# A transformer layer on eight cores: the bias of branch A read as 32 shifted rows of 160 and reversed in two halves

### What is the reference?

```python
def window_rel_bias(rel_bias):
    j = jnp.arange(CHUNK)[:, None]          # CHUNK = 64
    m = jnp.arange(A_WIN)[None, :]          # A_WIN = 128
    rel = m - (A_WIN_CHUNKS - 1) * CHUNK - j
    b = rel_bias[t5_bucket(rel)]
    b = jnp.transpose(b, (2, 0, 1)).astype(jnp.float32)
    return b.reshape(A_KV_HEADS, A_GROUP, CHUNK, A_WIN)

scores = jnp.einsum('bnqkgd,bnmkd->bnkgqm', q, kb) * (A_HEAD_DIM ** -0.5)
scores = jnp.where(valid, scores + window_rel_bias(rel_bias)[None, None], NEG)
```

### Which lines change?

`hank` has 32 partitions in place of 64, and each row has 160 values in place of 128. Query `j` needs the vector shifted by `63 - j`; shifts 0 to 31 are in the first 128 columns of the 32 rows, shifts 32 to 63 in the last 128. TensorE takes the two halves with one reversing matrix each, and so runs four products in place of two. The mask row goes with the second one. The reversing matrix is read by three transfers in place of one.

```diff
+SHIFTS = 32
+SPAN = WIN + CHUNK - SHIFTS
...
-        hank = sb("hank", [CHUNK + 1, A_HEADS, WIN], att)
-        flips = sb("flips", [CHUNK + 1, CHUNK], att)
+        hank = sb("hank", [SHIFTS + 1, A_HEADS, SPAN], att)
+        flips = sb("flips", [SHIFTS + 1, 2, CHUNK], att)
...
-        N_TABLES = 16 * 3
+        N_TABLES = 16 * 5
...
-            pool.dma_start(hank[0:CHUNK, :, :], bass.AP(scratch.tensor, 0, [[1, CHUNK], [REL, A_HEADS], [1, WIN]])).then_inc(hankel_in, 16)
+            pool.dma_start(hank[0:SHIFTS, :, :], bass.AP(scratch.tensor, 0, [[1, SHIFTS], [REL, A_HEADS], [1, SPAN]])).then_inc(hankel_in, 16)
...
-            act.dma_start(flips[:], flip).then_inc(tables_in, 16)
-            act.dma_start(hank[CHUNK:CHUNK + 1, :, :], mask_a).then_inc(tables_in, 16)
+            for far in range(2):
+                act.dma_start(flips[0:SHIFTS, far, :], flip[far * SHIFTS:(far + 1) * SHIFTS, :]).then_inc(tables_in, 16)
+            act.dma_start(flips[SHIFTS:SHIFTS + 1, 1, :], flip[CHUNK:CHUNK + 1, :]).then_inc(tables_in, 16)
+            act.dma_start(hank[SHIFTS:SHIFTS + 1, :, SPAN - WIN:SPAN], mask_a).then_inc(tables_in, 16)
...
-                mm(bank[3][par * T:(par + 1) * T, :], flips[:], hank[:, par * A_GROUP:(par + 1) * A_GROUP, :], start=True, stop=False,
-                   skip_group_check=True)
+                heads, rows_ = slice(par * A_GROUP, (par + 1) * A_GROUP), slice(par * T, (par + 1) * T)
+                mm(bank[3][rows_, :], flips[0:SHIFTS, 0, :], hank[0:SHIFTS, heads, 0:WIN], start=True, stop=False, skip_group_check=True)
+                mm(bank[3][rows_, :], flips[:, 1, :], hank[:, heads, SPAN - WIN:SPAN], start=False, stop=False, skip_group_check=True)
```

### What did one profiled run look like?

The page is one execution under the profiler, slowest core; times in us unless marked ns, Lnnn a source line. Parts: engine busy times, 40 slices in busy tenths (PEclk is TensorE's granted clock), DMA queues, the critical chain, the costliest instruction groups (busy, mean ns, idle before and its releaser), DMA issues.

```text
span 265.6 us, 2245 instructions; the slowest of 8 cores (263.3 to 265.6 us)
## 1 busy us (share of the span) xinstructions
PE 205.6 (77%) x867; PEld 76.0 (29%) x867; DVE 86.6 (33%) x184; ACT 50.9 (19%) x96; POOL 4.1 (2%) x15
## 2 busy tenths in 40 slices
PE   0995699999999899998519494797595785666585
PEld 0332233443234335562102131231121122211125
DVE  0248999230416758990161202100100020010005
ACT  1472132341652143120200002300000010000000
POOL 2100010000000000000000000000000000000000
PEclk9999599999999999998877979598979999999999
DMA  6999999999999999999999999999999999999961
GB/s 208 285 344 337 341 346 271 372 327 347 348 326 343 331 337 332 339 344 337 343 339 337 339 345 344 329 343 328 332 352 334 348 326 332 341 345 342 338 233 56
DMA packets 13725, 85.93 MB, mean 323 GB/s; under 512 B 1638, under 2 KB 2318, under 8 KB 5137
## 3 DMA queue, kind: packets, MB, share of 16 engines
q1 hardware_dynamic: 13252, 85.27, 94.7%
q0 software_dynamic: 112, 0.27, 0.7%
q10 hardware_dynamic: 350, 0.25, 0.4%
HBM read 85.50 MB, written 0.27 MB: 323 GB/s over the span
## 4 chain that ended last, share of the span: by engine, by line
DMA 48%; PE 39%; DVE 6%; ACT 3%; issue 1%; SPq 1%; DVEq 0%; ACTq 0%
PE bank L737 14%; DMA ring<-w_ffn_gate 12%; DMA ring<-w_down 12%; DMA ring<-w_ffn_up 11%; DMA ring<-w_br 11%; PE bank L778 3%; PE bank L777 3%; PE bank L748 3%; PE bank L776 2%; DMA V<-in_rows 2%; DVE u L560 2%; PE bank L819 2%; PE bank L820 2%; PE bank L874 1%; PE bank L744 1%; PE bank L930 1%
## 5 line engine op out<-in xcount | busy, mean ns | idle before, releaser
L737 PE MATMUL bank<-ring,u 128*64 128x512 f32 (+2 forms) x288 | 70.4, 607 | 19.1 <-DMA ring<-w_ffn_up 10.2
L534 DVE CUSTOM_DVE_ANT_0 junk<-ring,csilu,lane 128x1024 f32<-128x1024 f32 x32 | 41.0, 1281 | 16.1 <-DMA ring<-w_ada 15.6
L737 PEld LDWEIGHTS bank<-ring,u 128*64 128x64 f32 x288 | 23.3, 146 | 62.8 <-issue 23.1
L737 PE MATMUL bank<-ring,fT 128*64 128x512 f32 (+1 forms) x136 | 20.9, 448 | 9.6 <-DMA ring<-w_down 9.0
L714 DVE TENSOR_TENSOR sg<-sg,bank 128x512 f32<-128x512 f32 (+1 forms) x3 | 1.9, 643 | 53.3 <-ACT sg L511 53.3
L513 ACT ACTIVATE fT<-bank 128x512 f32<-128x512 f32 (+1 forms) x3 | 1.7, 562 | 76.2 <-PE bank L1024 76.2
L737 PE MATMUL bank<-ring,csb 128*64 128x512 f32 x64 | 15.5, 605 | 0.0
L737 PEld LDWEIGHTS bank<-ring,fT 128*64 128x64 f32 x136 | 8.1, 136 | 21.8 <-DMA ring<-w_down 11.9
L737 PE MATMUL bank<-ring,oAT 128*64 128x512 f32 x16 | 6.1, 907 | 7.0 <-DMA ring<-w_br 6.9
L386 ACT ACTIVATE u<-u,mod,gs 128x512 f32<-128x512 f32 x8 | 6.5, 813 | 20.6 <-DVE gs L541 19.9
L776 PE MATMUL bank<-ring,u 128*128 128x256 f32 x16 | 6.1, 465 | 5.2 <-DVE grow L564 5.2
(11 more groups left out here) (181 smaller groups left out, 182.1 us busy)
## 6 DMA issues: line engine op xcount, KB each, us to landing
ring<-w_ada SPq DMA_DIRECT2D x16, 1024.0 KB, 20.3
ring<-w_down SPq DMA_DIRECT2D x9, 1024.0 KB, 29.9
ring<-w_gate SPq DMA_DIRECT2D x8, 1024.0 KB, 22.2
ring<-w_ffn_gate SPq DMA_DIRECT2D x8, 1024.0 KB, 34.5
ring<-w_ffn_up SPq DMA_DIRECT2D x8, 1024.0 KB, 32.8
ring<-w_ga SPq DMA_DIRECT2D x4, 1024.0 KB, 15.2
ring<-w_gb SPq DMA_DIRECT2D x4, 1024.0 KB, 16.3
ring<-w_br SPq DMA_DIRECT2D x4, 1024.0 KB, 26.1
```

What stands on the lines that cost most here:

```text
L534: product = nc.vector.tensor_tensor_reduce(out=junk[:], in0=w[:, n * D:(n + 1) * D], in1=csilu[:], scale=1.0, scalar=bcol[:, b_at + at + k ...
L737: last = mm(dst[half * T:(half + 1) * T, 0:n], left, w[:, half * n:(half + 1) * n], start=start, stop=stop)
```

### How long did it take before?

| | |
|---|---|
| time, median of 3 runs (lowest to highest) | 266.57 us (266.45 to 266.83) |
| the profiled execution's own time | 267.41 us |
| span of its slowest core (all: 263.3 to 265.6) | 265.6 us |
| PE busy | 205.6 us (77%) |
| DVE busy | 86.6 us (33%) |
| ACT busy | 50.9 us (19%) |
| moved by DMA | 85.93 MB, mean 323 GB/s |
| DMA engines busy, tenths, in 40 equal slices of the span | 6999999999999999999999999999999999999961 |
| GB/s of slices 5 to 8 (26.6 to 53.1 us) | 341 346 271 372 |
| GB/s of slices 13 to 18 (79.7 to 119.5 us) | 343 331 337 332 339 344 |
| queue of the slabs (q1) | 85.27 MB, 94.7% of the DMA engines |
| queue of GpSimd (q0) | 0.27 MB, 0.7% of the DMA engines |

### What was predicted before the run?

The prediction took the kernel to be bound by its transfers where the change acts. With PE's lag kept off the end, 266.57 - 0.8 = 265.8 us was forecast, in a range of 265.1 to 266.8 us.

### Did it help?

Slower: a run takes 1.4% more time than it did.

The changed kernel takes 270.74 us (median of 9 runs, 270.0 to 272.65). The kernel before took 266.98 us (10 runs) beside it; the ratio is 1.0141, with a 95% interval from 1.0112 to 1.0171. It is slower by 1.4%, about 3.8 us, where 0.3% faster was forecast. Medians are over all runs; some executions fall in a slower state, with a lower clock on the cores of one die, and the ratios with their intervals leave these out.

A forecast was written before the change was run, and what follows sets the result against it.

The forecast's parts named there:

- What bounds the kernel: Where the change acts, transfers bind; DMA time taken out brings the end forward as much: 0.7 to 0.95 us removed.
- What TensorE gets: At the bias products, two more 512-column products, same-half pairs following each other, cost PE 1.0 to 2.4 us more.
- TensorE's lag stays off the end: Behind the bias products, the 28.04 us wait and slabs queued ahead from 80 to 120 us keep PE's lag off the end.
- its other side: PE's lag up to 2.4 us frees slabs late, queue dry about 1.5 us, end 267.3 us; chance of slower 0.08.
- The bias's latency and the two small transfers: Bias used only at 81.7 us, so latency worth nothing; two more small transfers at ACT's queue start, 0.05 us at most.

### Why was the prediction wrong?

**The main cause.** TensorE gets four bias products in place of two, ordered so that the two for one half of the output rows come first and the two for the other half behind them, and they run one after the other: 4.0 us in place of 1.0. The granted clock falls to 0.50 right behind them on six of eight cores of the profiled execution, which makes the next products another 2.7 to 3.2 us late. The output gate then frees its buffers so late, on the cores that were late already, that the weight stream runs dry near 100 us: on the slowest core, with 5.7 us of lag, the DMA share from 99 to 105 us is 0.16 where it had been 0.97. With only the order of the four changed, so that neighbours write different halves and overlap, the kernel took 1.0006 times the kernel before (0.9989 to 1.0022), where the change took 1.0141. With the order left and one more buffer in the ring, it took 0.9977 times the kernel before (0.9940 to 1.0014), on another chip; what the larger ring gives the kernel before was not measured.

**What bounds the kernel: the slab transfers do, and engine time taken from them comes back.** This held. The changed transfers with two products took 265.69 us against 266.41, ratio 0.9976 (0.9956 to 0.9996). The forecast was 0.8 us, the measurement 0.6 to 0.7. The queue of the bias fell from 1.89 to 0.83 us of the engines, a saving of 1.1 us where 0.7 to 0.95 was forecast.

**What TensorE gets: 1.0 to 2.4 us more. Mis-sized twice.** The serial products came to 3.0 us more. The forecast went no higher than 2.4 us, with some overlap left in it; the trace shows no overlap anywhere, not even where the far product of one half of the output rows is followed by the near product of the other: four starts 1.00 us apart. Those two have 33 and 32 rows. The Trainium skill, "TensorEngine Tiling (Array Packing)", Key Properties, says that changing the tiling mode drains TensorE; the row counts here change at each product, and this trace agrees in so far as the pair of 33 and 32 rows in different halves does not overlap, 1.00 us from start to start, where pairs of one row count do. It shows no time for the drain itself: a pair of one row count takes the same 1.0 us. No run here held the order and took away the change of shape, so this is not shown. The same page says that different tiles can execute in parallel, which the trace of the reordered kernel bears out: two products into different halves take 1.0 us together.

The second part was not in the forecast at all: the clock. It falls from 1.00 to 0.50 behind 4.0 us of these products, for about 6.8 us, and a slab product then takes 3.68 us in place of 1.94. The Trainium skill, "TensorE: Matmul & The Clock Gate", What's actually happening, says that the clock is set by how busy TensorE has recently been; in this trace TensorE is busy in all of the 4.0 us ahead of the fall, so the profile's busy time does not tell it. Products of the full array, 3.1 or 5.9 us long in the same place, left the clock at 1.00 on every core.

**TensorE's lag stays off the end, since PE waits 28 us for a slab behind it and the DMA engines are busy. This is the step that failed.** Both readings were true and neither answers the question. A 28 us wait of TensorE at 120 us does not protect the stream from buffers freed late at 100 us, and a busy share of 1.00 says that the queue has not been empty, not how near it is to it. The kernel before had the number that tells: the shortest time from issue to landing. For the slabs of the output gate it was 10.4 us on core 3, for one issued at 96.0 us; the same slab of the changed kernel, issued at 101.9 us into an empty queue, landed in 6.4 us. So it could be issued about 4 us later without landing later; on cores 1 and 5 the same subtraction gives 4.4 and 4.9 us (10.2 less 5.8, 10.5 less 5.6). The runs agree: a lag of 3.1 us at the full clock cost 0.4% (ratio 1.0042, 1.0010 to 1.0075), and the two cores of the changed kernel that kept their clock ended at 264.2 and 263.2 us, no later than before; the three cores with lags of 5.7 to 6.0 us and a share of 0.15 to 0.19 from 100 to 105 us ended at 267.6 to 269.1 us. Two cores with lags of 6.1 and 6.2 us, but 2 to 4 us earlier at the bias products, ended at 265.5 and 264.5 us, so the time at which the buffers come free counts, and not the lag alone. The forecast named this very chain as its other side, with a lag of 2.4 us and the end at 267.3 us, and gave slower a chance of only 0.08. The lag was more than twice that.

**The bias's latency and the two small transfers are worth nothing.** Nothing contradicts it: the changed transfers alone made the kernel faster.

Two more things are left open. The stream of the slowest core also moves only 315 GB/s from 105 to 120 us, at a share of 0.99, where it had moved 344; no run looked for the reason. And a lag of 5.9 us at the full clock cost 0.9% (ratio 1.0087, 1.0038 to 1.0136) beside the 1.4% of the change, so whether the lower clock costs something beyond the lag it makes is not settled.

### What carries over to other kernels?

Where a stream of transfers bounds a kernel, find its thinnest point before you call an engine's lag harmless: the shortest time from issue to landing, less the time of a transfer that finds the queue empty, is the most lag that a buffer's reader may have (here 4 to 5 us, and 3.1 us already cost 0.4%), and it is checked at the reader that frees the buffers, not at the next long wait. Four matmuls of 64 output columns took 2.0 us here with both first parts ahead of both second parts, so that neighbours wrote different halves, and 4.0 us with each half's two parts in a row; so when such a matmul is split into accumulating parts, try all first parts ahead of all second parts. And a short run of such small products may cost the clock of what stands behind it, so its price is read from the lines after it too.

### What did the runs show of the hardware?

The fall of the clock was not expected, as PE was never idle. Behind 4.0 us of serial products with 32 or 33 rows and 64 columns the granted clock went to 0.50 on six of eight cores of one execution and on seven of eight of another; behind 2.0 us of the same products in overlapping pairs it averaged 0.66 from 85 to 90 us on three of eight; behind 1.0 us of such a pair, and behind 3.1 or 5.9 us of full-array products, it stayed at 1.00 on all. Whether it is the few rows, the few columns or the lack of overlap that lets the clock fall is not separated. Cores of one execution differ in this, and the spans with them: 263.2 us on a core that kept its clock and 269.1 us on one that lost it.

A slab of 1 MB that found the queue empty landed 6.4, 5.8 and 5.6 us after its issue, on cores 3, 1 and 5 of the changed kernel. The stream needs about 3.1 us for its bytes at 340 GB/s, so some 2.5 to 3.3 us, as an estimate from these numbers, pass between the issue and the start of the stream.
